# A two-layer hybrid decoder step: expert units worked off in pairs, and the inputs of the dense and the S5 stage split before their norm is known

### Which function is being tuned?

```python
def rms_norm(x, g):
    xf = x.astype(jnp.float32)
    y = xf * lax.rsqrt(jnp.mean(xf * xf, axis=-1, keepdims=True) + RMS_EPS) * g.astype(jnp.float32)
    return y.astype(x.dtype)

def swiglu_ffn(x, norm_g, w_gate, w_up, w_down):
    xn = rms_norm(x, norm_g)
    return (jax.nn.silu(xn @ w_gate) * (xn @ w_up)) @ w_down
...
    xn = rms_norm(x, norm_g)          # s5_layer
    u = (xn @ w_in).astype(f32)
...
def moe_ffn(x, norm_g, w_router, b_router, w_gate, w_up, w_down):
    ...
    out = jnp.zeros((b * t, d), jnp.float32)
    for e in range(N_EXPERTS):
        h = jax.nn.silu(xn @ w_gate[e]) * (xn @ w_up[e])
        out = out + combine[:, e:e + 1] * (h @ w_down[e]).astype(jnp.float32)
```

### What does the change do?

Gate and up of two units are done as one pair: the moving operand of a matmul takes 256 columns from each of two neighbouring slots, so that 24 matmuls of 512 columns replace 48 of 256. SiLU, the product with up, and the split of the transposed hidden values are done once for a pair; the transpose of a pair stands ahead of the next pair's gate and up, the four times three down matmuls behind it. Each unit is loaded by two transfers, gate and up rows (8 KB a partition) when the gate and up matmuls that used the place are done, down rows (4 KB a partition) when the down matmuls are done. In the dense stage and at the S5 input, the tokens are weighed with the gain and split as each chunk of them is ready, without the factor of the norm; VectorE multiplies the products by that factor instead (gate before SiLU, the hidden values, and u). The first two groups of the S5 stage are put in another order, the product of the first group's u ahead of the rest.

```diff
-SLOT = (6, 7, 5, 0, 1, 2, 3, 4)
-GU_BANK = [j % 3 for j in range(NF - 1)] + [1]
-J_INDEX, J_GATHER = 10, 16
+SLOT = (6, 7, 0, 5, 1, 2, 3, 4)
+NPR = NF // 2
+GU_BANK = [j % 3 for j in range(NPR - 1)] + [1]
+J_INDEX, J_GATHER = 3, 8
...
+        def gate_up_load(f, m):
+            sp.dma_start(moe_slot(SLOT[f % MSLOTS])[:, 0:2 * CH], dr["wmoe"][bass.ds(m, 1), :, 0:2 * CH].rearrange("a p c -> p (a c)")
+                         ).then_inc(S[f"ld{SLOT[f % MSLOTS]}"], 16)
+        def down_load(f, m):
+            sp.dma_start(moe_slot(SLOT[f % MSLOTS])[:, 2 * CH:3 * CH],
+                         dr["wmoe"][bass.ds(m, 1), :, 2 * CH:3 * CH].rearrange("a p c -> p (a c)")
+                         ).then_inc(S[f"dn{f // 2 % 4}"], 16)
         def unit_load(f, m):
-            sp.dma_start(moe_slot(SLOT[f % MSLOTS]), dr["wmoe"][bass.ds(m, 1)].rearrange("a p c -> p (a c)")
-                         ).then_inc(S[f"moe_in{SLOT[f % MSLOTS]}"], 16)
+            gate_up_load(f, m)
+            down_load(f, m)
...
-        for f in range(MSLOTS, NE * NF):
-            sp.wait_ge(S["used"], f - MSLOTS + 1)
-            unit_load(f, f)
+        pairs = NE * NPR
+        for p in range(4, pairs + 1):
+            if p < pairs:
+                sp.wait_ge(S["mgu"], p - 3)
+                for f in (2 * p, 2 * p + 1):
+                    gate_up_load(f, f)
+            if p > 4:
+                sp.wait_ge(S["used"], 2 * p - 8)
+                for f in (2 * p - 2, 2 * p - 1):
+                    down_load(f, f)
...
-        norm_sum(1, 7)
...
+                if c == 0:
+                    norm_sum(1, 7)
...
-        for quad in range(10):
+        norm_sum(2, 7)
+        u_chunk(0)
+        turn_b(0)
+        lag_blocks(0)
+        u_chunk(1)
+        s_in(0)
+        turn_b(1)
+        lag_blocks(1)
+        s_in(1)
+        for quad in range(2, 10):
             if quad < 8:
                 turn_b(quad)
                 lag_blocks(quad)
                 u_chunk(quad)
-            if quad >= 2:
-                s_out(quad - 2)
+            s_out(quad - 2)
...
-            def gate_up(f):
-                e, j = f // NF, f % NF
-                if first and f < AHEAD:
-                    pe.wait_ge(S["first_lo"], f + 1)
-                else:
-                    pe.wait_ge(S["chunk_lo"], at(NF, C_MOE + f + 1))
+            def gate_up(p):
+                e, j = p // NPR, p % NPR
+                for f in (2 * p, 2 * p + 1):
+                    if first and f < AHEAD:
+                        pe.wait_ge(S["first_lo"], f + 1)
+                    else:
+                        pe.wait_ge(S["chunk_lo"], at(NF, C_MOE + f + 1))
                 if j == 0:
                     pe.wait_ge(S["xg_lo"], at(2, 2 * e + 2))
-                before_ = [i for i in range(f) if GU_BANK[i % NF] == GU_BANK[j]]
+                before_ = [i for i in range(p) if GU_BANK[i % NPR] == GU_BANK[j]]
                 if before_:
-                    pe.wait_ge(S["mh"], at(NF, before_[-1] + 1))
-                hi, lo = wg_hi(f), moe_slot_lo(SLOT[f % MSLOTS])[:, 0:2 * CH]
-                o = ps[:, GU_BANK[j], 0:256]
+                    pe.wait_ge(S["mh"], at(NPR, before_[-1] + 1))
+                hi, lo = wg_pair(p), pair_lo(p)
+                o = ps[:, GU_BANK[j], :].rearrange("p (u c) -> p u c", u=2)
                 for k in range(KD):
                     c = slice(k * 256, (k + 1) * 256)
-                    mm(o, xg_hi[:, e % 2, k, :], hi[:, c], start=(k == 0), stop=False)
-                    mm(o, xg_hi[:, e % 2, k, :], lo[:, c], start=False, stop=False)
-                    m = mm(o, xg_lo[:, e % 2, k, :], hi[:, c], start=False, stop=(k == KD - 1))
+                    mm(o, xg_hi[:, e % 2, k, :], hi[:, :, c], start=(k == 0), stop=False)
+                    mm(o, xg_hi[:, e % 2, k, :], lo[:, :, c], start=False, stop=False)
+                    m = mm(o, xg_lo[:, e % 2, k, :], hi[:, :, c], start=False, stop=(k == KD - 1))
                 m.then_inc(S["mgu"], 1)
-            def turn(f):
-                pe.wait_ge(S["mh"], at(NF, f + 1))
-                if f:
-                    pe.wait_ge(S["mt_lo"], at(NF, f))
-                nc.tensor.transpose(ps[:, 5, 0:CAP], he[:, f % 2, :], ident).then_inc(S["mt_mm"], 1)
+            def turn(p):
+                pe.wait_ge(S["mh"], at(NPR, p + 1))
+                if p:
+                    pe.wait_ge(S["mt_lo"], at(NPR, p))
+                for u2 in range(2):
+                    m = nc.tensor.transpose(ps[:, 5, u2 * CAP:(u2 + 1) * CAP], he[:, u2, :], ident)
+                m.then_inc(S["mt_mm"], 1)
...
+            pairs = units // 2
+            for s in range(pairs + 1):
+                e, j = s // NPR, s % NPR
+                if s:
+                    turn(s - 1)
+                if s < pairs:
                     gate_up(s)
-                if 1 <= s <= units:
-                    turn(s - 1)
-                if s >= 2:
-                    down(s - 2)
-                if s >= units:
+                if s:
+                    down(2 * s - 2)
+                    down(2 * s - 1)
+                if s >= pairs:
...
+        def weighed_high(i, k, sem):
+            act.wait_ge(S[sem], k + 1)
+            to, of = xn_hi_at[:, k, :], x[:, k, :]
+            if i == 2:
+                to, of = to.rearrange("p (t i) -> p t i", t=TS), of.rearrange("p (i t) -> p t i", t=TS)
+            a(to, of, ACT.Copy, scale=gains[i][:, k:k + 1]).then_inc(S["xn_hi"], 1)
...
-        act.wait_ge(S["act"], 16 * 9)
-        norm(1)
-        input_high(xn_hi_at, 1)
...
+            chunk_high(C_GU + 2 * f + 2)
+            if f == 0:
+                norm(1)
+            act.wait_ge(S["gr"], f + 1)
+            g = sg[:, f % 2, :]
+            a(g, g, ACT.Silu).then_inc(S["gsil"], 1)
+            chunk_high(C_GU + 2 * f + 3)
...
+            for s in range(units // 2 + 1):
+                e, j = s // NPR, s % NPR
+                if s:
                     silu(s - 1)
-                if s >= 2:
-                    turned_high(s - 2)
-                if e and j == 2:
+                if 2 * s + 2 < units:
+                    gate_up_high(2 * s + 2, at)
+                if e and j == 1:
                     result(e - 1)
-                if s < units and e + 1 < ne and j - 2 in (J_GATHER, J_GATHER + 1):
-                    gathered(e + 1, j - 2 - J_GATHER)
-                if s + 2 < units:
-                    gate_up_high(s + 2, at)
-                if 1 <= s <= units:
-                    down_high(s - 1)
+                if s:
+                    turned_high(s - 1)
+                    down_high(2 * s - 2)
+                    down_high(2 * s - 1)
+                if 2 * s + 3 < units:
+                    gate_up_high(2 * s + 3, at)
...
+        def weighed_low(i, k):
+            dve.wait_ge(S["xn_hi"], KD * i + k + 1)
+            to, of, hi = xn_lo_at[:, k, :], x[:, k, :], xn_hi_at[:, k, :]
+            if i == 2:
+                to, hi = (a_.rearrange("p (t i) -> p t i", t=TS) for a_ in (to, hi))
+                of = of.rearrange("p (i t) -> p t i", t=TS)
+            V.scalar_tensor_tensor(out=to, in0=of, scalar=gains[i][:, k:k + 1], in1=hi, op0=ALU.mult, op1=ALU.subtract
+                                   ).then_inc(S["xn_lo"], 1)
...
+        def gate_scaled(f):
+            dve.wait_ge(S["gu_mm"], 2 * f + 1)
+            V.tensor_tensor(sg[:, f % 2, :], ps[:, f % 3, 0:T], rstd, ALU.mult).then_inc(S["gr"], 1)
...
-            V.tensor_tensor(hT[:, f, :], sg[:, f % 2, :], ps[:, 3 + f % 3, 0:T], ALU.mult).then_inc(S["h"], 1)
+            link(V.tensor_tensor(hT[:, f, :], sg[:, f % 2, :], ps[:, 3 + f % 3, 0:T], ALU.mult))
+            V.tensor_tensor(hT[:, f, :], hT[:, f, :], rstd, ALU.mult).then_inc(S["h"], 1)
...
+            weighed_low(2, mch)
+        inverse(2)
...
+            dve.wait_ge(S["u_mm"], quad + 1)
+            V.tensor_tensor(u[:, quad, :], ps[:, 4 + quad % 2, 0:T], rstd, ALU.mult).then_inc(S["u"], 1)
...
+            for s in range(units // 2 + 1):
+                e, j = s // NPR, s % NPR
+                if s:
                     hidden(s - 1)
-                if s >= 2:
-                    turned_low(s - 2)
-                if e and j == 2:
+                if 2 * s + 2 < units:
+                    gate_up_low(2 * s + 2, at)
+                if e and j == 1:
                     result(e - 1)
-                if s < units and e + 1 < ne:
+                if s:
+                    turned_low(s - 1)
+                    down_low(2 * s - 2)
+                    down_low(2 * s - 1)
+                if 2 * s + 3 < units:
+                    gate_up_low(2 * s + 3, at)
...
```

More of the change, by code:

```diff
@@ L263, in build @@
     now_id = v(M_RT + 800, 3, EXPERTS_A_LOOP, 4)
[L264 to L267, removed]
+    row_to, row_of = (v(M_RT + 848 + o, NE).bitcast(I32) for o in (0, 8))
+    found, row_f = v(M_RT + 864, NE, 4), v(M_RT + 896, 1)
+    tok_rms, tok_inv = v(M_RT + 900, 3), v(M_RT + 904, 3)
```

(163 more changed lines are left out.)

173 lines of the change are left out of this document (85 added, 88 removed).

### What did one profiled run look like?

The page is one execution under the profiler, slowest core; times in us unless marked ns, Lnnn a source line. Parts: engine busy times, 40 slices in busy tenths (PEclk is TensorE's granted clock), DMA queues, the critical chain, the costliest instruction groups (busy, mean ns, idle before and its releaser), DMA issues.

```text
span 1517.8 us, 27531 instructions
## 1 busy us (share of the span) xinstructions
PE 1392.7 (92%) x10456; PEld 1248.8 (82%) x10456; DVE 1106.0 (73%) x1628; ACT 844.7 (56%) x1285; POOL 352.7 (23%) x385
## 2 busy tenths in 40 slices
PE   5997688789999889895999999999999999999994
PEld 4755337789999778885999999999999999999994
DVE  4258844575564578753889898888988898989883
ACT  2222433434433355443777777777777777777772
POOL 3122220289989301000002003012030030300000
PEclk9998689899999989996999999999999999999997
DMA  7532627335566644163799999999999999999980
GB/s 264 196 111 82 183 88 291 115 142 208 208 225 227 218 150 157 58 255 132 268 368 347 385 354 377 370 346 380 360 372 371 356 369 371 353 379 360 373 322 16
DMA packets 67772, 398.76 MB, mean 263 GB/s; under 512 B 8242, under 2 KB 29810, under 8 KB 39730
## 3 DMA queue, kind: packets, MB, share of 16 engines
q1 hardware_dynamic: 57106, 366.59, 63.6%
q0 software_dynamic: 9088, 29.37, 6.5%
q10 hardware_dynamic: 1440, 0.96, 0.2%
HBM read 379.94 MB, written 16.95 MB: 261 GB/s over the span
## 4 chain that ended last, share of the span: by engine, by line
PE 83%; DVE 9%; ACT 3%; issue 2%; DMA 1%; ACTq 0%; SPq 0%; POOL 0%; DVEq 0%; POOLq 0%
PE ps L1042 11%; PE ps L1044 11%; PE ps L1043 11%; PE ps L1066 5%; PE ps L1067 5%; PE ps L1065 5%; PE ps L554 5%; PE ps L556 5%; PE ps L555 5%; PE ps L542 4%; PE ps L873 1%; PE ps L875 1%; PE ps L874 1%; PE ps L1052 1%; PE ps L893 1%
## 5 line engine op out<-in xcount | busy, mean ns | idle before, releaser
L1043 PE MATMUL ps<-ring_lo,split 128*128 128x256 f32 x1056 | 298.2, 282 | 0.0
L1042 PE MATMUL ps<-split 128*128 128x256 f32 x944 | 268.8, 285 | 1.5 <-DVE split L2101 1.5
L1044 PE MATMUL ps<-split 128*128 128x256 f32 x944 | 268.3, 284 | 0.0
L1548 DVE TENSOR_TENSOR ring_lo<-ring,chunk_hi 128x1024 fp32r<-128x1024 f32 x100 | 142.2, 1425 | 148.5 <-ACT chunk_hi L1123 148.2
L2046 DVE TENSOR_TENSOR ring_lo<-ring,split 128x2048 fp32r<-128x2048 f32 x88 | 201.6, 2290 | 38.2 <-ACT split L1421 37.7
L1043 PEld LDWEIGHTS ps<-ring_lo,split 128*128 128x128 f32 x1056 | 201.7, 191 | 4.9
L1123 ACT CAST chunk_hi<-ring 128x1024 fp32r<-128x1024 f32 x100 | 104.7, 1048 | 180.3 <-PE ps L556 146.0
L1042 PEld LDWEIGHTS ps<-split 128*128 128x128 f32 x944 | 181.5, 192 | 6.1 <-issue 1.9
L556 PE MATMUL ps<-xn_lo,chunk_hi 128*128 128x288 f32 x608 | 183.9, 302 | 0.0
L1044 PEld LDWEIGHTS ps<-split 128*128 128x128 f32 x944 | 181.5, 192 | 0.0
L1421 ACT CAST split<-ring 128x2048 fp32r<-128x2048 f32 x88 | 169.4, 1925 | 0.0
(11 more groups left out here) (366 smaller groups left out, 3365.3 us busy)
## 6 DMA issues: line engine op xcount, KB each, us to landing
ring<-wmoe SPq DMA_DIRECT2D x132, 1536.0 KB, 8.8
arena<-wmoe SPq DMA_DIRECT2D x44, 1536.0 KB, 8.7
ring<-wpre SPq DMA_DIRECT2D x41, 1536.0 KB, 6.7
ring<-ck SPq DMA_DIRECT2D x40, 128.0 KB, 3.2
s_b<-arena POOLq DMA_DIRECT2D x8, 640.0 KB, 3.9
arena<-s_b SPq DMA_DIRECT2D x8, 640.0 KB, 4.8
arena<-cv POOLq DMA_DIRECT2D x32, 128.0 KB, 2.5
ring<-cv POOLq DMA_DIRECT2D x32, 128.0 KB, 2.9
```

The costliest lines, as they stand in the source:

```text
L1042: mm(o, xg_hi[:, e % 2, k, :], hi[:, c], start=(k == 0), stop=False)
L1043: mm(o, xg_hi[:, e % 2, k, :], lo[:, c], start=False, stop=False)
L1044: m = mm(o, xg_lo[:, e % 2, k, :], hi[:, c], start=False, stop=(k == KD - 1))
L1548: V.tensor_tensor(ring_lo[:, n % RING, w], ring[:, n % RING, w], chunk_hi[:, c % 2, :], ALU.subtract).then_inc(S["chunk_lo"], 1)
```

### What were the times without the change?

| | |
|---|---|
| time, median of three runs | 1517.95 us (1514.96 to 1520.3) |
| the profiled execution: its time, its span | 1519.51 us, 1517.8 us |
| busy share of the span: PE, PEld, DVE, ACT, POOL | 92%, 82%, 73%, 56%, 23% |
| chain that ended last: PE, DVE, ACT, issue, DMA | 83%, 9%, 3%, 2%, 1% |
| traffic | 398.76 MB, of which 176 units of 1536 KB; mean 263 GB/s |
| GB/s, the highest of 40 equal slices | 385 |
| router of the expert stage to the last store | about 690 us to the end |

### Faster or slower?

The kernel now needs 2.7% less time.

The changed kernel takes 1476.24 us (median of four, 1475.17 to 1478.28) against 1517.06 us before: a ratio of 0.9731, 95% interval 0.9709 to 0.9752, 40.8 us less. The profiled execution has a span of 1475.0 us against 1517.8.

What follows compares the result with a forecast made beforehand. It took TensorE, busy 100 us of 100, to bound the expert stage, so the distance between matmul starts counts. Gains and losses of 20 + 9 + 5 - 2 = 32 us took 1518 to 1486 us, range 1466 to 1505.

Steps and rivals of the forecast that it cites:

- Wide matmuls: Expert stage: one matmul of 512 columns for two of 256 saves 0.010 us, over 88 pairs about 21 us.
- The 1 us that the forecast took off for VectorE beside the gather: Expert stage: 1 us taken off the gain for places where the gather crowds VectorE.
- The norm ahead of the dense stage: Before the dense stage: TensorE starts again after the first few chunks are split, 5 us won back.
- The norm ahead of S5: Before S5: of 11 us on ScalarE and VectorE, splitting ahead leaves a short rest; 9 us won back.
- The extra products of VectorE: Dense steps: two more VectorE products each hide behind TensorE except where GpSimd works beside VectorE; 2 us lost.
- The strongest way to the other side: Expert stage: DMA moves smaller pieces at 340 GB/s, costing 51 us, about 1557 us in all; slower given 0.07.

### Why was the prediction right, and where its sum was off?

The prediction was 32 us less, 1486 us in a range from 1466 to 1505, for two reasons: fewer and wider matmuls in an expert stage that TensorE bounds, and no norm between the stages. Both are main causes of the measured 40.8 us: with the gate and up matmuls made 256 columns wide again the changed kernel lost 13.6 us (1489.82 instead of 1476.24), and a kernel with the expert pairs alone, its norms, splits and S5 order as before, took 1491.86, 15.6 more than the whole change. About 7 us come from buffers that the change moved by 64 bytes, and up to 3.5 from the first gather; neither was in the forecast. Four terms of its sum had other sizes.

- **Wide matmuls: forecast 21 us, measured 13.6.** The forecast took 0.228 us for a wide gate and up matmul, from five down matmuls of the same width, against 0.238 for two narrow ones, so 0.010 us less. Two thirds of the saving came, 0.0064 us for each by the expert period. Wide gate and up matmuls start 0.231 us apart, and the five down matmuls of one unit were too small a sample: in the unit just before they take 1.16 us (1002.72 to 1003.88), 0.232 each. The whole expert stage became 16.4 us shorter (802.94 to 786.54); the moved buffers, below, are 4 to 5 us of it. The 1 us that the forecast took off for VectorE beside the gather was not measured by itself. The Trainium skill, "TensorE: Matmul & The Clock Gate", section "Back-to-back issue gap", gives for an isolated matmul the columns at 2.4 GHz and about 2.5 ns; by that estimate two narrow ones would lose 2.5 ns to a wide one, and here they lose 6.4.
- **The norm ahead of the dense stage: forecast 5 us, measured 7.8.** From the first of its last sums of squares to the first gate product TensorE needed 9.98 us before (276.64 to 286.62) and 2.18 after (276.56 to 278.74). The forecast counted only the wait for the first split chunk, not the last sums of squares, of which a pair now runs behind the first chunk's products.
- **The norm ahead of S5: forecast 9 us for the early split alone, measured about 7, and the order on top.** The stretch from the first down product to the GLU took 181.36 us with the expert pairs alone, 174.42 with the early split in the old order, and 170.20 in the new one. The forecast read 11 us in which the chain runs over ScalarE and VectorE as time to be won, but TensorE was busy for most of them, with transposes and the first products; it waited 2.69 us in one piece, and that for a transfer. About 2 of the 7 us belong to this transfer and not to the norm: it is now issued when the last down matmul is done, no longer after its result is added, and the wait is gone (read from the traces; not tried by itself). The forecast gave the order no term; undoing it alone cost 6.6 us (1482.82 us; the intervals of the ratio to the kernel before, 0.9709 to 0.9752 with the new order and 0.9764 to 0.9798 without, do not overlap). The new order has the second group's product at hand while the first group's u is scaled and spread, a wait of 3.43 us before.
- **The granted clock, which the forecast left out.** From the last down matmul to the first output product of S5 TensorE's clock stood at its lower level, 1.2 GHz, for 20.5 us before and for 6.8 after, with 12.4 and 6.3 us of waits. TensorE was busy for 18.0 and 6.8 us of these; at half the pace, an estimate from these figures, that is 9.0 and 3.4 us lost. So some 5.6 of the 12.8 us by which this stretch became shorter are work done at the higher level, and the rest are waits that went. They are part of the two gains named in the term before.
- **The extra products of VectorE: forecast 2 us of loss, measured about 2.4 for the dense stage as a whole.** It took 153.26 us with the expert pairs alone and 155.69 with the early split, in the same memory layout. The products are not all of it: 1.30 us is a wait for the third chunk of weights, which the norm's root and reciprocal now hold up. TensorE's waits for VectorE's low parts of the weights between 300 and 345 us grew from 1.8 to 3.8 us, and the start of the stage became faster. No run tried the products by themselves.
- **Where things lie in memory, which the forecast left out: about 7 us.** The change made the arena, the buffer of most intermediate values, 64 bytes shorter, and so moved the ring of weight slots and the high parts of weight chunks behind it. Moving them by 64 bytes alone, the other way, made the kernel before 7.7 us faster (1509.52 us); putting them back where they had been made the changed kernel 6.4 us slower (1482.65 us). It shows in stages that the change does not touch: the dense stage with the same instructions took 157.47 us before, 154.48 moved and 153.26 with the expert pairs alone. Part of it is the pace: between 340 and 425 us the distance between matmuls there went from 0.1355 us to 0.1345 when moved. A larger part are TensorE's waits for VectorE, 4.4 us before and 1.6 moved. Why a place has this effect is not settled. The Trainium skill, "SBUF — State Buffer", section "Who interferes with whom", says that TensorE never waits for another engine at its ports; no run here shows whether that holds in this kernel.
- **The first gather, which the forecast left out: up to 3.5 us.** GLU, router and first gather took 87.36 us before and 83.83 after; four other runs with the new gather took 83.6 to 85.4, and the moved kernel before 86.97. The stores of y now wait for the first gather, which lands after 5.04 us instead of 6.65, and the scaled rows are handed on in halves. Only the trace shows this; it was not tried by itself.

The strongest way to the other side did not come: the smaller transfers were to move at 340 GB/s and to cost 51 us. From 1000 to 1100 us they moved 376 GB/s with TensorE busy all the time, and with each unit in one transfer the kernel took 1479.26 us, about 3 us more, with intervals that overlap. The DMA moved more than the 363 GB/s of before at a like share (0.97 against 0.96), so that share was not yet a limit; the transfers followed the pace of TensorE.

So the mechanism held, two thirds of the term of the wide matmuls came, and the place, the S5 order with its higher clock, and the gather more than made up for it. That the sum came within 10 us is in part luck, as terms that it had too large and causes that it did not have offset each other.

### What carries over to other kernels?

Where one engine is busy without a gap, cost a change by the distance between starts on it, and take that distance from the very same kind of instruction and from many of them: five starts of the same width with other operands were off by a third of the gain. Take work that a reduction holds up (the scaling by a norm) out of the operand of the next product and into its result, and look at what the first two groups of the next stage wait for, and at the granted clock behind each wait: here some 5.6 us of the gain at the S5 stage were the clock (an estimate). Before crediting half a per cent of a change to its idea, move the buffers alone: a new size of one buffer moves all behind it.

### What was not expected of the hardware?

- A shift of 64 bytes of two buffers, with not one instruction changed, was worth 7.7 us of 1517 (0.5%, interval 0.993 to 0.9957), and 6.4 us the other way in the changed kernel.
- The same width of matmul had several paces in the expert stage (means from 1000 to 1300 us): 0.231 us from start to start with the moving operand in two pieces of 256 columns, 0.227 with one of 512 in the changed kernel, but 0.231 with one of 512 when only the ring of weight slots and the high parts of weight chunks lay 64 bytes further on. So the place is enough to make the difference; what the two pieces do was not tried by itself.
- Around TensorE's waits of 2.4 to 3.4 us in the S5 stage its granted clock stood at the lower level for 3.4 or 6.8 us. At that level 16 input products took 3.66 us, and 1.90 us at the higher.
- 376 to 379 GB/s into the ring from 1000 to 1100 us at a DMA share of 0.95 to 0.97: 379 with rows of 12 KB, 376 with rows of 8 and 4 KB.
